# Second norm turned between its scaling and its gain, a reordered merge start, a two-pass last norm and split last weights in a layer step

### Which function is being tuned?

```python
def layer_norm(x, g, b):
    ...
    y = (xf - mu) * lax.rsqrt(var + LN_EPS) * g.astype(jnp.float32) + b.astype(jnp.float32)
...
    merged = (g[:, :, 0] * (o_a @ p['p_a']) + g[:, :, 1] * (o_b @ p['p_b'])
              + g[:, :, 2] * (o_m @ p['p_m']))
    return merged @ p['w_o'], wkv_new, shift_new, k_buf, v_buf
...
    gl = (xt @ w_group).astype(jnp.float32) + b_group.astype(jnp.float32)
    el = ((xt @ w_router).astype(jnp.float32) + b_router.astype(jnp.float32))
...
        h = jax.nn.silu(xb @ e_gate[e]) * (xb @ e_up[e])
        return h @ e_down[e]
...
        xp = layer_norm(ALPHA * xp + hp, ln1_g[l], ln1_b[l])
        xp = layer_norm(ALPHA * xp + hier_moe(xp, *moe_w), ln2_g[l], ln2_b[l])
```

### Which lines change?

- The second norm's tiles are turned as soon as they are scaled. Gain and bias are applied when the turned tile is evicted, half of its chunks by ScalarE and half by VectorE, from a transposed copy of them (`lnT`). Gain and bias of the untransposed tile follow on VectorE. The turn of a tile stands between the two halves of the next tile's projection, its logits after them.
- In the merge, column 0 is finished before any product of column 1 is made.
- Block numbers are found by scaling and rounding in place of a row of comparisons.
- The last norm has two passes of VectorE over each tile, (x - mean) * gain and then * rstd + bias; ScalarE makes the root alone.
- The last expert's down weights are loaded in two halves, and the product waits for the second half at its third chunk.
- GpSimd reads the number of extra blocks before the last scatter.

```diff
+HALF_DOWN = 0.5 / SB - 0.5
+WHOLE = 1.5 * 2.0 ** 23
...
-        def extra_blocks(eng, body):
-
-            n = eng.value_load(ovfi.bitcast(I32)[0:1, XB:XB + 1], min_val=0, max_val=XB)
+        def extra_count(eng):
+            return eng.value_load(ovfi.bitcast(I32)[0:1, XB:XB + 1], min_val=0, max_val=XB)
+
+        def extra_blocks(eng, body, n=None):
+            n = extra_count(eng) if n is None else n
...
+            sp.dma_start(lnT, I["ln1_T"]).then_inc(s["out_in"], 16)
...
-            down_load(NE - 1, (NE - 2) % 3, NE - 4)
+            sp.wait_ge(s["y_mm"], NE - 1)
+            sp.dma_start(ed[0][:, 0:2, :], wd[NE - 1][:, 0:2, :]).then_inc(s["ew0d_in"], 16)
+            sp.dma_start(ed[0][:, 2:4, :], wd[NE - 1][:, 2:4, :]).then_inc(s["out_in"], 16)
...
-            pe.wait_ge(s["mgw1_in"], 32)
-            for g in (1, 2):
-                pe.wait_ge(s["proj_used"], g)
-                project(1, g, 2 * (g - 1))
             pe.wait_ge(s["head_recip"], 2)
             pe.wait_ge(s["gate_out"], G_MERGE + 2)
             for j in range(NJ):
...
                 for h in range(2):
                     last = mm(bank(4 + 2 * (j % 2) + h, NH), const("sel8t", NJ, P)[0:HA, j, :], rn[0:HA, h * NH:(h + 1) * NH])
                 last.then_inc(s["gn_mean"], 1)
-            pe.wait_ge(s["proj_used"], 3)
+            pe.wait_ge(s["proj_used"], 1)
             gate_tile(G_MERGE + 2, (G_MERGE + 2) % 2, (G_MERGE + 2) // 2, 0)
             pe.wait_ge(s["oa_ready"], 1)
-            for q in range(2):
-                project(q, 0, 4 + 2 * q)
+            project(0, 0, 4)
+            pe.wait_ge(s["mgw1_in"], 32)
+            pe.wait_ge(s["proj_used"], 2)
+            project(1, 1, 2)
+            pe.wait_ge(s["gate_out"], G_MERGE + 3)
+            project(1, 2, 0)
+            project(1, 0, 6)
             with pe.Fori(1, KD // 2) as i:
                 for q in range(2):
                     pe.wait_ge(s[f"mgw{q}_in"], i * 32 + 32)
...
                         project(q, g, 4 + 2 * (step % 2))
             pe.wait_ge(s["merged"], KD + 2)
 
-            pe.wait_ge(s["out_in"], 80)
+            pe.wait_ge(s["out_in"], 96)
             def logits(step):
                 u = tile_at(1, step)
-                pe.wait_ge(s["x1T_ready"], step + 1)
+                pe.wait_ge(s["x1T_ready"], 2 * step + 2)
                 for c in range(KD):
                     last = mm(bank(6, Q, NG + NE)[0:rows(u), u, :], x1T[:, c, u * P:u * P + rows(u)], wr[:, c, :], c == 0, c == KD - 1)
                 return last
 
+            def turn_normed(step):
+                u = tile_at(1, step)
+                n = rows(u)
+                pe.wait_ge(s["ln_scaled"], step + 1)
+                if step:
+                    pe.wait_ge(s["x1T_ready"], 2 * step)
+                for c in range(KD):
+                    last = turn(bank(4, KD, P)[:, c, 0:n], x1[0:n, u, c::KD])
+                last.then_inc(s["x1_turned"], 1)
+
             pe.wait_ge(s["gate_out"], N_GATE)
-            for step in range(Q + 1):
-                if step < Q:
-                    t = tile_at(1, step)
-                    if step >= 2:
-                        pe.wait_ge(s["h_used"], step - 1)
-                    if t == NT:
-                        for c in range(KD):
-                            for h in range(2):
-                                last = mm(bank(0, 512)[h * 64:h * 64 + B, :], MG[:, c, T:N], wo[h][:, c, :], c == 0, c == KD - 1)
-                    else:
-                        for h in range(2):
-                            for c in range(KD):
-                                last = mm(bank(2 * (step % 2) + h, 512), MG[:, c, t * P:t * P + P], wo[h][:, c, :], c == 0, c == KD - 1)
-                    last.then_inc(s["h_made"], 1)
-                if step >= 1:
-                    u = tile_at(1, step - 1)
-                    n = rows(u)
-                    pe.wait_ge(s["x_normed"], Q + step)
-                    if step >= 2:
-                        pe.wait_ge(s["x1T_ready"], step - 1)
+            for c in range(KD):
+                for h in range(2):
+                    last = mm(bank(0, 512)[h * 64:h * 64 + B, :], MG[:, c, T:N], wo[h][:, c, :], c == 0, c == KD - 1)
+            last.then_inc(s["h_made"], 1)
+            for step in range(1, Q):
+                t = tile_at(1, step)
+                if step >= 2:
+                    pe.wait_ge(s["h_used"], step - 1)
+                for h in range(2):
                     for c in range(KD):
-                        last = turn(bank(4, KD, P)[:, c, 0:n], x1[0:n, u, c::KD])
-                    last.then_inc(s["x1_turned"], 1)
-                if step >= 2:
-                    logits(step - 2)
+                        last = mm(bank(2 * (step % 2) + h, 512), MG[:, c, t * P:t * P + P], wo[h][:, c, :], c == 0, c == KD - 1)
+                    if h == 0:
+                        turn_normed(step - 1)
+                last.then_inc(s["h_made"], 1)
+                logits(step - 1)
+            turn_normed(Q - 1)
...
-            def down_step(e, q, n):
+            def down_step(e, q, n, half_in=None):
...
-            down_step(NE - 1, (NE - 2) % 3, (NE - 2) // 3)
+            down_step(NE - 1, 0, (NE - 2) // 3, 112)
...
-                copy(x1T[:, :, t * P:t * P + n], bank(4, KD, P)[:, :, 0:n]).then_inc(s["x1T_ready"], 1)
-
-            layer_norm(x1, 1, 0, before=lambda t: x1_turned(t - 1) if t >= 1 else None)
-            x1_turned(Q - 1)
+                for c in range(KD // 2, KD):
+                    last = act.activation(x1T[:, c, t * P:t * P + n], bank(4, KD, P)[:, c, 0:n], ACT.Identity,
+                                          bias=lnT[:, 1, c:c + 1], scale=lnT[:, 0, c:c + 1])
+                last.then_inc(s["x1T_ready"], 1)
+
+            act.wait_ge(s["out_in"], 96)
+            layer_norm(x1, 1, 0, after=x1_turned)
...
-            layer_norm(x1, 2, 1, tail=True)
+            for u in range(Q):
+                t = tile_at(2, u)
+                n = rows(t)
+                act.wait_ge(s["ln_stats"], 2 * Q + u + 1)
+                act.activation(rstd[0:n, t, :], mv[0:n, t, 1:2], ACT.Sqrt, bias=eps[0:n, 0:1]).then_inc(s["ln_std"], 1)
...
                         v.wait_ge(s["ln_scaled"], (pas - 1) * Q + u + 1)
-                        tt(x[0:n, i, :], x[0:n, i, :], gb[0:n, 0, :], ALU.mult).then_inc(s["ln_gained"], 1)
-                        if tail:
-                            v.drain()
-                            tt(x[0:n, i, :], x[0:n, i, :], gb[0:n, 1, :], ALU.add).then_inc(s["x_normed"], 1)
+                        if turned:
+                            turned(i, u)
+                        tt(x[0:n, i, :], x[0:n, i, :], gb[0:n, 0, :], ALU.mult)
+                        v.drain()
+                        tt(x[0:n, i, :], x[0:n, i, :], gb[0:n, 1, :], ALU.add).then_inc(s["x_normed"], 1)
...
-            attention_branches(0)
+            v.wait_ge(s["gate_sig"], 1)
+            for g in (1, 2):
+                v.wait_ge(s["proj_made"], g)
+                gated(0, 0, g, 2 * (g - 1), g == 1)
             v.wait_ge(s["head_root"], 2)
             v.reciprocal(rn[0:HA, :], rn[0:HA, :]).then_inc(s["head_recip"], 1)
-            attention_branches(1)
...
-            for o in range(2):
-                v.wait_ge(s["proj_made"], 5 + o)
-                gated(o, o, 0, 4 + 2 * o, False)
-                v.sem_inc(s["merged"], 1)
+            v.wait_ge(s["proj_made"], 3)
+            gated(0, 0, 0, 4, False)
+            v.sem_inc(s["merged"], 1)
+            v.wait_ge(s["gate_sig"], 2)
+            for n, (g, b) in enumerate(((1, 2), (2, 0), (0, 6))):
+                v.wait_ge(s["proj_made"], 4 + n)
+                gated(1, 1, g, b, n == 0)
+            v.sem_inc(s["merged"], 1)
...
-            layer_norm(x1, 1, residual, 0)
+            def x1_turned(t, at):
+                n = rows(t)
+                v.wait_ge(s["x1_turned"], at + 1)
+                for c in range(KD // 2):
+                    last = ts(x1T[:, c, t * P:t * P + n], bank(4, KD, P)[:, c, 0:n], lnT[:, 0, c:c + 1], ALU.mult,
+                              lnT[:, 1, c:c + 1], ALU.add)
+                last.then_inc(s["x1T_ready"], 1)
+
+            layer_norm(x1, 1, residual, 0, turned=x1_turned)
...
-            ts(qb, rank, float(SB), ALU.is_ge)
-            ts(nx, cnt, float(SB), ALU.is_gt)
-            v.drain()
-            for q in range(2, N // SB + 1):
-                stt(qb, rank, float(SB * q), qb, ALU.is_ge, ALU.add)
-                stt(nx, cnt, float(SB * q), nx, ALU.is_gt, ALU.add)
-                v.drain()
+            ts(qb, rank, 1.0 / SB, ALU.mult, HALF_DOWN, ALU.add)
+            ts(nx, cnt, 1.0 / SB, ALU.mult, HALF_DOWN - 1.0 / SB, ALU.add)
+            v.drain()
+            ts(qb, qb, WHOLE, ALU.add)
+            ts(nx, nx, WHOLE, ALU.add)
+            v.drain()
+            ts(qb, qb, WHOLE, ALU.subtract)
+            ts(nx, nx, WHOLE, ALU.subtract, 0.0, ALU.max)
...
```

(37 more changed lines are left out.)

### What did one profiled run look like?

How to read it: one execution, slowest core, us unless ns; L and a number is a source line. 1 busy time by engine, 2 the same in 40 slices (tenths; PEclk the granted TensorE clock), 3 DMA queues, 4 the chain that set the end, 5 groups by cost and what they waited for, 6 DMA issues and landing times.

```text
span 1321.8 us, 21992 instructions
## 1 busy us (share of the span) xinstructions
PE 1133.8 (86%) x9315; PEld 792.9 (60%) x9315; DVE 432.0 (33%) x824; ACT 238.1 (18%) x413; POOL 98.7 (7%) x92
## 2 busy tenths in 40 slices
PE   7999989999899999999899944999877777777775
PEld 4888866777678888877774533455444444444432
DVE  5200003576555676524342245111111111111116
ACT  4000011234621111121110110121111111111102
POOL 0400000000000000000001100111111111111110
PEclk9999998899999999999999955999999999999998
DMA  9342242312221101242638064999999999999974
GB/s 332 124 137 64 79 143 63 89 49 72 56 53 56 50 27 46 64 157 75 244 110 336 32 282 178 387 420 425 421 422 425 422 423 424 424 423 422 423 295 194
DMA packets 53346, 293.04 MB, mean 222 GB/s; under 512 B 9995, under 2 KB 12109, under 8 KB 41738
## 3 DMA queue, kind: packets, MB, share of 16 engines
q1 hardware_dynamic: 48098, 283.55, 55.3%
q0 software_dynamic: 5184, 8.54, 1.7%
HBM read 277.11 MB, written 24.23 MB: 228 GB/s over the span
## 4 chain that ended last, share of the span: by engine, by line
PE 60%; DMA 25%; DVE 5%; SPq 4%; ACT 2%; issue 2%; DVEq 1%; POOL 0%; POOLq 0%; ACTq 0%
PE psum L717 57%; DMA arena<-in_e_down 19%; DVE arena L1536 3%; SPq L673 3%; PE psum L722 3%; DMA arena<-in_e_up 3%; ACT arena L1291 1%; DMA arena<-scratch_x,arena 1%; DMA arena<-in_p_abm 1%; DVE arena L1539 1%; DVEq L1571 0%; DMA arena<-in_w_mem_kv 0%; DMA arena<-in_w_in 0%; DMA arena<-scratch_ya 0%; SPq L661 0%
## 5 line engine op out<-in xcount | busy, mean ns | idle before, releaser
L717 PE MATMUL psum<-arena 64*64 64x64 f32 (+9 forms) x8808 | 1068.4, 337 | 151.9 <-DMA arena<-in_e_gate 31.8
L717 PEld LDWEIGHTS psum<-arena 64*64 64x64 f32 (+3 forms) x8808 | 738.5, 152 | 459.4 <-issue 218.8
L1291 ACT ACTIVATE arena<-psum 128x512 f32<-128x512 f32 (+11 forms) x144 | 88.1, 635 | 657.1 <-PE psum L717 393.6
L1536 DVE TENSOR_TENSOR arena<-arena,psum 128x256 f32<-128x256 f32 (+3 forms) x136 | 74.6, 548 | 342.5 <-PE psum L717 202.7
L1536 DVE TENSOR_TENSOR arena<-arena 128x1024 f32<-128x1024 f32 (+16 forms) x173 | 133.7, 784 | 33.5 <-PE psum L717 8.7
L722 PE MATMUL psum<-arena 128*128 128x128 f32 (+5 forms) x507 | 74.8, 281 | 22.1 <-DMA arena<-scratch_x,arena 8.1
L722 PEld LDWEIGHTS psum<-arena 128*128 128x128 f32 (+5 forms) x507 | 54.8, 145 | 54.6 <-issue 32.1
L1536 DVE TENSOR_TENSOR arena<-psum,arena 128x256 f32<-128x256 f32 (+4 forms) x85 | 47.0, 564 | 68.6 <-PE psum L717 64.4
L2186 POOL TENSOR_TENSOR arena<-arena 128x1024 f32<-128x1024 f32 (+1 forms) x10 | 27.2, 2733 | 469.0 <-DVE arena L1536 469.0
L2127 DVE COPY arena<-arena 128x1 uint32 (+1 forms) x32 | 4.9, 154 | 153.9 <-PE psum L717 153.9
L2231 POOL DMA_INDIRECT arena<-scratch_x,arena x32 | 32.7, 1023 | 283.0 <-DVE arena L2118 242.0
(11 more groups left out here) (114 smaller groups left out, 200.1 us busy)
## 6 DMA issues: line engine op xcount, KB each, us to landing
arena<-in_e_gate SPq DMA_DIRECT2D x32, 2048.0 KB, 36.9
arena<-in_e_up SPq DMA_DIRECT2D x32, 2048.0 KB, 36.9
arena<-in_e_down SPq DMA_DIRECT2D x21, 2048.0 KB, 36.8
arena<-in_w_in SPq DMA_DIRECT2D x46, 512.0 KB, 3.9
arena<-in_e_down SPq DMA_DIRECT2D x44, 512.0 KB, 34.4
scratch_gates<-arena SPq DMA_DIRECT2D x24, 260.0 KB, 4.1
arena<-scratch_gates SPq DMA_DIRECT2D x8, 780.0 KB, 4.5
arena<-in_p_abm SPq DMA_DIRECT2D x8, 640.0 KB, 5.7
```

The lines of the kernel that those rows point to most:

```text
L717: return pe.matmul(out, a, b, start=start, stop=stop)
L1291: return act.activation(out, a, ACT.Copy)
L1536: return v.tensor_tensor(out, a, b, op)
```

### How long did it take before?

| | before |
|---|---|
| median of three runs | 1317.51 us |
| profiled execution, its own time | 1323.6 us |
| its span | 1321.8 us |
| TensorE busy | 1133.8 us (86%) |
| VectorE busy | 432.0 us (33%) |
| ScalarE busy | 238.1 us (18%) |
| GpSimd busy | 98.7 us (7%) |
| chain that ended last | PE 60%, DMA 25%, DVE 5%, SPq 4% |

### What happened to the run time?

New time over old: 0.9898, so faster.

The kernel after took 1305.43 us (median of five runs, 1300.15 to 1307.04), the kernel before, beside it, 1315.1 us (five runs, 1314.08 to 1317.7). The ratio is 0.9898, 95% interval 0.9877 to 0.9919; of 1317.51 us that is 13.4 us less, between 10.7 and 16.2 us. The two medians are only 9.7 us apart, and the means of the five runs each (1315.8 and 1303.9 us) 11.9 us, so no one figure for the gain is good to better than some 2 us. The profiled execution of the kernel after took 1307.04 us with a span of 1304.8 us; against the 1321.8 us of before this is 17.0 us, more than the timed difference. The profiled execution of before (1323.6 us) lies 6 us above the median of its timed runs, and the traces say where the excess is.

What follows compares the result with a forecast made beforehand. The prediction took the chain to the last expert as released by expert weights streaming at 420 to 425 GB/s. Terms 3.7 + 3.6 + 2.6 + 3 + 0.5 = 13.4 us took 1317.5 to 1304.1 us, range 1299 to 1312.

Steps and rivals of the forecast that it cites:

- the end follows the gathers: Expert weights' stream restarts only when the first gathers have landed; whatever reaches the gathers earlier moves the end by as much.
- The merge: Column 1's products (about 9.5 us) cover TensorE's weight waits of 4.26 and 0.48 us; new ScalarE wait about 1 us; gain 3.7 us.
- The second norm: Last tile: turning without gain and bias and earlier logits gain 7.0 us, later projection costs 3.2, eviction 0.2; gain 3.6 us.
- The block numbers: Between ranking and gathers: fourteen operations in 3.42 us become six in about 1.3 us; gain 2.6 us.
- The last norm: Behind the stream: VectorE's work per tile stays about 4.3 us, idle times of 1.89 and 1.61 us fill; gain 3 us.
- The count read ahead: GpSimd's reading of the number of extra blocks before the last scatter gives 0.5 us.
- the weights in halves: Last expert's down weights: gives nothing, as turned hidden rows and weights release the last down product at the same moment.
- The feared slower side: Gathers queue behind weight loads sent about 5 us later, 9.5 instead of 3.4 us each; end near 1320 us; slower 0.03.

### Why the prediction came out right, and which of its terms did not

The change took 10 to 13 us off (1315.1 to 1305.43 us in the medians, which is 9.7 us; 11.9 us in the means; 13.4 us by the ratio of 0.9898, 95% interval 0.9877 to 0.9919), and 13.4 us were forecast. The main cause is that the expert weights' stream, which sets the end, could begin earlier: the first gathered rows are turned 9.6 us sooner after the merge's start (231.4 us before, 221.8 us after; 221.4 and 226.3 us in two further kernels with the same instructions up to there), and behind the stream the last norm is 4.1 us shorter. Each of the three larger parts, put back alone, brought its stretch back: the merge took 111.4 us instead of 105.0, ranking to gathered rows 25.8 us instead of 22.8, the last norm 24.3 us instead of 20.3. Their ratios to the kernel before (0.9945, 0.9942 and 0.9951) point the same way, but their intervals overlap that of the whole change. That the total agrees is luck: some terms were too small, others too large. What the two profiles let one put down to the change is 5.7 (merge) + 1.1 (second norm) + 2.8 (block numbers) + 4.1 (last norm) - 2.2 (read-back) = 11.5 us; with means over the kernels that share a stretch's instructions it is 4.7 + 0.5 + 2.9 + 4.0 - 2.6 = 9.5 us.

- That the end follows the gathers held. With the comparisons put back, the gathered rows were turned 2.9 us later after the ranking, and the experts behind it took as long as ever (468.5 against 468.2 us).
- The merge was forecast at 3.7 us: waits of 4.26 and 0.48 us for weights gone, a new wait of 1 us. TensorE's idle time in the stretch changed by that (7.1 us before, 3.3 us after), though not piece by piece: the long wait went, the short one stayed (0.61 us), the new one was 0.79 us, and one of 0.40 us for VectorE went too. With the order put back alone the long wait returned (4.13 us). The stretch fell by more, 5.7 us. What the term left out is the clock: in the 20 us behind the long wait the granted clock was 0.91 of full speed in the mean, so part of the time was spent at 1.2 instead of 2.4 GHz, and the products took about 1.8 us more. With the order put back alone the clock behind the wait was 0.91 again, and the loss was 1.5 us. The Trainium skill, in TensorE: Matmul & The Clock Gate, section HAM oscillation — how this bites in real kernels, says that waiting for transfers between groups of products throws the array back to the slow clock; by that rule the term had to be larger than the wait, and the trace agrees at this place. For the stretch as a whole a gain from the clock is not shown: the clock also falls around the group sums, by more or less in different runs of the same instructions, and TensorE was busy for 103.6 and 104.9 us in the two kernels with the old order and for 101.6 to 104.6 us, 103.1 in the mean, in the six with the new one. In the means the stretch fell from 111.0 to 106.3 us, 4.7 us, and part of the 5.7 us is luck.
- The second norm was forecast at 3.6 us (7.0 gained, 3.2 and 0.2 given back). The stretch from the first output projection to the ranking took 95.1 us before and with the old form put back alone, and 94.0 us after, 1.1 us less; but five kernels with the new instructions read 93.5 to 96.0 us, 94.5 in the mean, so 0.5 us is the better figure. This is the step that failed. Leaving out gain and bias shortened the way from the last residual to its turn from 8.6 to 5.0 us, and the logits behind it from 6.9 to 3.6 us, as said. But the last projection ended 4.3 us later, not 3.2: beside the turn and the logits put ahead of it, TensorE stood 1.55 us before the first turn, for a table load of ScalarE of 1.28 us. Moving ScalarE's wait for the transposed gain and bias to its first use put that load behind the merge's last sigmoid; TensorE's wait fell to 0.46 us and the stretch to 92.9 us, below all five. The Trainium skill, in ScalarE: Activation LUTs, section What ACT_TABLE_LOAD costs, gives 1283 ns for the load; the trace has 1.28 us. And the eviction was priced at 0.2 us, by its length (1.03 us before, 1.51 us after) and not by what ran beside it: the old copy was covered by another tile's logits, and for the new one TensorE stood 1.60 us. Together this is 3.6 + 3.3 - 4.3 - 1.6 = 1.0 us.
- The block numbers were forecast at 2.6 us and gave 2.8 us, by the stretch from the ranking to the gathered rows (25.6 to 22.8 us); with the comparisons back it was 25.8 us, and 22.7 to 22.9 us in all six kernels without them.
- The last norm was forecast at 3 us and gave 4.1 us (24.4 to 20.3 us), and 4.0 us with the old form put back alone. The idle times filled as said; the term left out that the 8-row tile's passes, 2.5 us, would be done before the first large tile arrived.
- The count read ahead was to give 0.5 us, and none of it shows. Before, reading it took 0.49 us of the chain that ended last, between the last scatter and the read of the outputs. After, the last wait of that chain is the one for the rows read back, and the outputs are no longer on it. From the last scatter to the first read of the outputs are 4.55 us before and 4.77 us after; where that time goes in the kernel after was not followed further, and no run put this piece back.
- That the weights in halves would give nothing held: with one load, the last down product started 4.88 us after the one ahead of it, with halves 4.83 us.
- Not foreseen: from the last scatter to the first statistics the kernel after needs 2.2 us more. TensorE waits 4.48 instead of 2.73 us for the rows read back, and its products then run at a granted clock of 0.82 instead of 0.88. Six kernels, each the kernel after with one part altered, show it too (16.0 to 16.6 us against 13.5 us), with the whole load and with the old last norm as well, so neither of these causes it. VectorE's first operation on the rows starts 38.8 us after the issue of the last weights, 38.7 to 38.8 us in the six and 37.1 us before. What delays them was not found. The count read ahead and the load of the transposed gain and bias are in all seven kernels, so they are not excluded.
- Why the two profiles differ by 17.0 us, more than the timed runs: 3.5 us of it lie ahead of the first changed instruction (that place is reached at 574.9 to 582.3 us in eight profiles), and 2.0 us lie in the experts, where the first one ran at a granted clock of 0.77 after and 0.70 before; the kernel whose only alteration was the whole last load had 0.68 and 470.2 us there, like before. Neither goes with the change.

The feared slower side, gathers queuing behind weights sent out later, did not come: the gather that the chain waits for behind the first expert took 8.9 us after and 9.5 us before.

### What carries over to other kernels?

Look at the granted clock behind a wait of TensorE before pricing the wait, and take that cost from several profiles: here it was 1.8 and 1.5 us behind the wait itself, but busy times with the same instructions were 3 us apart. Price an eviction by what it is hidden behind, not by its length. When a step is moved ahead of another to shorten the way to the first, add up all that now stands before the second: here a way shorter by 3.6 us came with 4.3 us of work and waits put ahead of it. Where a program has a semaphore wait ahead of ScalarE's first use of another function, see in the trace on which side of the wait the table is loaded.

### What did the runs show of the hardware?

With the same instructions the start of the merge lies anywhere from 574.9 to 582.3 us, and the merge itself takes 104.8 to 107.5 us, TensorE busy for 101.6 to 104.6 us of it. A change of 3 us in such a stretch can't be told from one profile, and a wait's own length is the better witness. The clock can fall without a long wait: in one kernel TensorE was busy for the whole of 5 us around the group sums, behind a wait of 0.79 us, and the granted clock was 0.50. Eviction of 128 by 1024 elements with gain and bias, in eight pieces on two engines at once (1.51 and 1.36 us), took longer than a plain copy of them in one piece on one engine (1.03 us); how much of that is the pieces and how much the gain and bias was not separated.
